# A decoder layer on eight cores: where the squared decay is computed, and the order of VectorE's scans, copies and normalisation

## The diff under test

ScalarE squares the decay of all four blocks in one operation per tile, in place of four products on GpSimd. ScalarE no longer copies the convolution's output of blocks 2 and 3 to bf16, nor squares half of x; VectorE does both. The scan of the fourth block of the tile before moves ahead of the third projection. In own tiles the scans, copies and products are reordered, and x is normalised two tiles ahead instead of one.

```diff
 # TensorE: pe_ss waits for s_xsq alone, pe_G for s_lxb alone
 # ScalarE, act_lru, block j
                     if t >= 2:
-                        h.wait_ge(s_a2, g - 7)
+                        h.wait_ge(s_scan, g - 7)
                     h.activation(out=ab[p][:, j, 0:W], in_=trb[g % 2][:, 0:W], func=AF.Exp, scale=SM(S_HCLA, j),
                                  bias=SM(S_HCLA, j)).then_inc(s_a, 1)
-                    if j < 2:
-                        h.wait_ge(s_c, g + 3)
-                        h.wait_ge(s_i, g + 1)
-                        h.activation(out=lxb[g % 2][:, 0:W], in_=PS[3 + (g + 2) % 3][:, 0:W],
-                                     func=AF.Copy).then_inc(s_lxa, 1)
...
-                if 3 <= t and t + 3 < NT:
-                    n = t + 3
-                    h.wait_ge(d_xb[n % 3], 16 * (n // 3 + 1))
-                    h.wait_ge(s_sx, n)
-                    for i in (2, 3):
-                        h.activation(out=xsq[:, 2 * i:2 * i + 2, 0:TW[n]], in_=xT[n % 3][:, 2 * i:2 * i + 2, 0:TW[n]],
-                                     func=AF.Square).then_inc(s_xsqA, 1)
...
-                h.wait_ge(s_a2, 4 * t + 4)
+                h.wait_ge(s_a, 4 * t + 4)
+                if t > 0:
+                    h.wait_ge(s_u, 4 * t)
+                h.activation(out=omb[:, :, 0:W], in_=ab[p][:, :, 0:W], func=AF.Square).then_inc(s_a2, 1)
+                h.wait_ge(s_a2, t + 1)
 # VectorE, dve_xsq: all four parts for every tile
-            if n >= 6 and i >= 2:
-                return
 # VectorE, dve_lru, own tiles
                     dve_st(h, t, 0)
+                    dve_lx(h, t, 2)
                     dve_scan(h, t - 1, 0)
                     dve_cin(h, t, 0)
                     dve_st(h, t, 1)
+                    dve_lx(h, t, 3)
                     dve_scan(h, t - 1, 1)
                     dve_cin(h, t, 1)
                     dve_st(h, t, 2)
-                    if n < NT:
-                        dve_hT(h, n)
                     dve_scan(h, t - 1, 2)
                     dve_st(h, t, 3)
+                    dve_cin(h, t, 2)
+                    dve_cin(h, t, 3)
                     dve_scan(h, t - 1, 3)
-                    dve_cin(h, t, 2)
...
-                    dve_cin(h, t, 3)
...
                         dve_gc(h, n, 2)
+                        if n + 1 < NT:
+                            dve_hT(h, n + 1)
                         dve_gc(h, n, 3)
 # VectorE, dve_lru, tiles before the own ones
                 dve_st(h, t, 0)
+                dve_lx(h, t, 2)
...
+                dve_lx(h, t, 3)
                 dve_st(h, t, 1)
...
-                if n == OWN0:
-                    dve_hT(h, n)
...
                 dve_scan(h, t - 1, 2)
+                dve_scan(h, t - 1, 3)
                 nx = t + 2 if t < 2 else t + 3
+                dve_zx(h, n, 2)
                 if n < OWN0:
                     dve_xsq(h, nx, 0)
-                dve_zx(h, n, 2)
                 dve_lx(h, n, 0)
...
                 dve_lx(h, n, 1)
-                dve_scan(h, t - 1, 3)
                 if KV(t, 1) is not None:
                     dve_kv(h, KV(t, 1))
+                if n + 1 == OWN0:
+                    dve_hT(h, OWN0)
                 if n == OWN0:
-                    for j in range(4):
+                    for j in range(3):
                         dve_gc(h, n, j)
+                    dve_hT(h, n + 1)
+                    dve_gc(h, n, 3)
 # GpSimd, pool_lru
-                for j in range(4):
-                    h.wait_ge(s_a, 4 * t + j + 1)
-                    if t > 0:
-                        h.wait_ge(s_u, 4 * (t - 1) + j + 1)
-                    h.tensor_tensor(out=omb[:, j, 0:W], in0=ab[t % 2][:, j, 0:W], in1=ab[t % 2][:, j, 0:W],
-                                    op=ALU.mult).then_inc(s_a2, 1)
```

More of the change, by code:

```diff
@@ L151, in build_nc @@
             sem(n) for n in ("s_kv", "s_kvA", "s_kvD", "s_xsm", "s_ssm", "s_lnm", "s_rsm", "s_mT"))
[L153 to L156, removed]
+        s_xsq, s_sx, s_ln_x, s_rsb, s_hT, s_wgA, s_wgD = (
+            sem(n) for n in ("s_xsq", "s_sx", "s_lnx", "s_rsb", "s_hT", "s_wgA", "s_wgD"))
+        s_z, s_zx, s_zh, s_c, s_lxb, s_r, s_i, s_th, s_ti, s_a, s_a2, s_sqh, s_sq, s_st, s_u, s_scan, s_hst = (
+            sem(n) for n in ("s_z", "s_zx", "s_zh", "s_c", "s_lxb", "s_r", "s_i", "s_th", "s_ti", "s_a", "s_a2", "s_sqh",
                              "s_sq", "s_st", "s_u", "s_scan", "s_hst"))
@@ L249, in pe_ss @@
             W = TW[n]
[L250 to L254, removed]
+            h.wait_ge(s_xsq, 4 * n + 4)
             if n == 4:
@@ L284, in pe_G @@
             W, g = TW[t], 4 * t + j
-            if j < 2:
-                h.wait_ge(s_lxb, 2 * t + j + 1)
-            else:
-                h.wait_ge(s_lxa, 2 * t + j - 1)
+            h.wait_ge(s_lxb, g + 1)
             if j == 0:
@@ L547, in dve_hT @@
             h.wait_ge(s_rsb, t + 1)
-            h.wait_ge(s_xsq, 24 + 2 * (t - 6) + 2)
-            h.wait_ge(s_xsqA, 2 * (t - 6) + 2)
+            h.wait_ge(s_xsq, 4 * t + 4)
             for i in range(4):
@@ L623, in dve_lru @@
                                             op0=ALU.mult, op1=ALU.mult).then_inc(s_dgD, 1)
-                    dve_cin(h, t, 3)
[L625 to L628, removed]
-                        dve_zx(h, n, 2)
[L630 to L635, removed]
+                        continue
+                    dve_zx(h, n, 0)
+                    dve_zx(h, n, 1)
+                    dve_lx(h, n, 0)
+                    dve_zx(h, n, 2)
+                    dve_gc(h, n, 0)
+                    dve_lx(h, n, 1)
+                    dve_zx(h, n, 3)
+                    dve_gc(h, n, 1)
+                    dve_gc(h, n, 2)
+                    if n + 1 < NT:
+                        dve_hT(h, n + 1)
+                    dve_gc(h, n, 3)
                     if t + 3 < NT:
```

## What the kernel has to compute

```python
h = rms_norm(x, mix_norm_g)
lru_x, lru_gate, conf_a, conf_b = jnp.split(h @ w_in, 4, axis=-1)      # four blocks of 512 channels
lru_x = causal_dwconv(lru_x, lru_conv_w, lru_conv_b)                    # 4 taps
# rg_lru, by channel and position:
r = sigmoid(lru_x @ w_a + b_a);  i = sigmoid(lru_x @ w_x + b_x)         # 8 heads of 64
log_a = -8.0 * r * softplus(-lam)
a = exp(log_a)                                                          # the decay
u = sqrt(-expm1(2.0 * log_a)) * (i * lru_x)                             # sqrt(1 - a*a)
h[s] = a[s] * h[s-1] + u[s]                                             # the scan
y_lru = h * gelu(lru_gate)
c = conf_a * sigmoid(conf_b);  c = silu(layer_norm(causal_dwconv(c)))   # 31 taps
x = x + concat([y_lru, c]) @ w_out
# then cross-attention into 256 memory tokens, a gated FFN with a 3-tap convolution, a final norm
```

## Baseline

| | |
|---|---|
| time, median of 3 | 1482.2 us (lowest 1481.83) |
| the profiled execution: its time, and the span of its slowest core | 1481.61 us, 1480.1 us |
| busy, share of the span: PE, DVE, ACT, POOL | 85%, 60%, 45%, 23% |
| all scans of 512, 480 and 416 positions, 64 of them | 124.4 us busy, 1943 ns mean |
| chain that ended last | PE 68%, DVE 10%, issue 8%, ACT 7% |

### Profiler output for the unedited kernel

One profiled execution on the slowest core, in us unless ns is written; L12 is line 12 of the kernel. 1 busy time (PEld: TensorE's weight loads), 2 busy tenths in 40 slices (PEclk: granted clock), 3 DMA queues, 4 the chain that ended last, 5 costly groups with the idle time before them and its releaser, 6 DMA issues.

```text
span 1480.1 us, 21864 instructions; the slowest of 8 cores (1468.7 to 1480.1 us)
## 1 busy us (share of the span) xinstructions
PE 1261.1 (85%) x6760; PEld 653.3 (44%) x6760; DVE 891.1 (60%) x1440; ACT 665.2 (45%) x1142; POOL 345.4 (23%) x411
## 2 busy tenths in 40 slices
PE   3778667769899799998889978999999999999874
PEld 1223223224444455554445544555555555555431
DVE  4686777777676623443456556655666656666555
ACT  1768666756574634422655444222222222223452
POOL 3447453433257500000334540000010100100000
PEclk9888878879999999999999999999999999999987
DMA  9737482320200092006000254006060140500027
GB/s 121 104 58 113 59 114 27 37 33 1 34 14 2 5 207 75 1 15 100 1 1 2 32 83 58 1 1 86 1 86 1 19 68 1 86 1 1 29 64 136
DMA packets 54447, 69.46 MB, mean 47 GB/s; under 512 B 1856, under 2 KB 44992, under 8 KB 54336
## 3 DMA queue, kind: packets, MB, share of 16 engines
q0 software_dynamic: 43552, 51.12, 24.8%
q1 hardware_dynamic: 10784, 16.95, 5.0%
HBM read 110.80 MB, written 8.39 MB: 81 GB/s over the span
## 4 chain that ended last, share of the span: by engine, by line
PE 68%; DVE 10%; issue 8%; ACT 7%; DMA 3%; POOL 2%; DVEq 0%; ACTq 0%; POOLq 0%
PE ps L180 66%; DVE mx L1106 1%; DVE RX L803 1%; DMA WS<-w_in 1%; DMA WS<-w_q 1%; ACT RX L433 1%; ACT KVR L1278 1%; DVE WS L1313 1%; PE ps L293 1%; DVE XTB L553 1%; PE ps L297 1%; POOL XTB L1479 1%; DVE RX L523 1%; ACT RX L438 1%; DMA XTB<-xT 1%
## 5 line engine op out<-in xcount | busy, mean ns | idle before, releaser
L180 PE MATMUL ps<-WS,XTB 128*128 128x410 bf16 x1270 | 249.3, 344 | 55.5 <-DVE WS L1313 31.8
L180 PE MATMUL ps<-WS 128*128 128x410 bf16 (+1 forms) x1398 | 258.6, 340 | 10.9 <-DMA WS<-w_q 6.3
L180 PE MATMUL ps<-XTB,WS 128*128 128x416 bf16 (+2 forms) x1024 | 219.4, 366 | 11.7 <-DVE WS L577 7.4
L1273 ACT ACTIVATE KVR<-ps,pvs 128x410 f32<-128x410 f32 x120 | 82.9, 691 | 312.7 <-PE ps L180 312.5
L180 PEld LDWEIGHTS ps<-WS,XTB 128*128 128x128 bf16 x1270 | 123.1, 99 | 166.1 <-issue 76.3
L180 PEld LDWEIGHTS ps<-WS 128*128 128x128 bf16 x1398 | 136.9, 98 | 122.7 <-issue 18.5
L180 PE MATMUL ps<-MIXR,WS 128*128 128x410 bf16 (+2 forms) x992 | 185.0, 332 | 0.0
L180 PE MATMUL ps<-TMP,WS 128*128 128x410 bf16 (+1 forms) x864 | 166.8, 339 | 3.7 <-DVE RX L1125 3.7
L180 PEld LDWEIGHTS ps<-XTB,WS 128*128 128x128 bf16 x1024 | 100.1, 101 | 119.2 <-issue 39.5
L180 PE MATMUL ps<-TMP 128*128 128x512 bf16 (+5 forms) x340 | 98.5, 406 | 55.6 <-DVE RX L535 54.5
L1313 DVE TENSOR_TENSOR WS<-KVR,ps 128x410 bf16<-128x410 f32 x120 | 69.0, 575 | 113.1 <-ACT KVR L1278 110.1
(11 more groups left out here) (155 smaller groups left out, 1454.6 us busy)
## 6 DMA issues: line engine op xcount, KB each, us to landing
WS<-w_up POOLq DMA_DIRECT2D x24, 512.0 KB, 11.9
XTB<-xT POOLq DMA_DIRECT2D x22, 512.0 KB, 10.4
RX<-xT SPq DMA_DIRECT2D x5, 1640.0 KB, 28.9
y<-RX SPq DMA_DIRECT2D x16, 410.0 KB, 6.2
XTB<-w_down POOLq DMA_DIRECT2D x6, 1024.0 KB, 21.2
XTB<-xT POOLq DMA_DIRECT2D x10, 416.0 KB, 8.6
WS<-w_kv POOLq DMA_DIRECT2D x4, 1024.0 KB, 11.6
WS<-w_in POOLq DMA_DIRECT2D x4, 512.0 KB, 14.7
```

The source lines that it names most:

```text
L180: ins = h.matmul(out, l, r, start=(i == 0), stop=(i == len(pairs) - 1))
L1273: h.activation(out=acc[k % 4], in_=PS[k % 3][:, 2:2 + TU], func=AF.Identity, scale=P("fcw", 48 + hc), bias=P("fcb", hc)).then_inc(s_aff, 1)
```

## On the chip

Change in run time: -2.4%.

The changed kernel takes 1447.7 us (median of 4, 1445.5 to 1448.7) against 1482.2 us before (median of 3): a ratio of 0.976, with a 95% interval of 0.974 to 0.978. Executions in which one die of the chip, or both, ran at a lower granted clock, and so longer, are left out of every time and ratio here. The profiled execution spans 1444.0 us on its slowest core.

The account below looks back on a forecast made before the run. No engine full: a scan held beside GpSimd's products sets the steady tiles' period. Gains of 26 us (tiles 4 to 10), about 2 for each of four own tiles and 4 at the end, less 4, make 34: 1448 us, range 1430 to 1468.

Parts of the forecast that it names:

- The held scan: Steady tiles: a scan held 7.87 us instead of 1.27 sets the period; freeing it gives 26 us over tiles 4 to 10.
- all the squares of a tile on GpSimd: GpSimd in the recurrence stage: the change takes 2.03 us of squares per tile from it.
- The scalings: Tiles 7 to 10: scalings stay behind the copies and meet GpSimd's products, 2.68 us against 1.13 alone; 4 us gained per tile.
- ScalarE loses as much as it gains: ScalarE, per tile: two copies (0.6 each) and two squares (1.88) go, one four-block square near 2.09 comes; no loss.
- The normalised x: Own tiles: its 4.8 us just before its matmuls leaves the path, about 2 us each for four tiles.
- The end of the stage: End of the recurrence stage, where GpSimd's diagonals precede its squares: 4 us gained.
- VectorE's added work: VectorE in the recurrence stage: about 2.7 us more per tile, going into its waits; 4 us taken off the gain.
- The feared other side: VectorE falls behind, scans meet products in every tile, 17 tiles lose up to 2 us: 1500 us; no chance of its own.

## Review

### Why the prediction was right in its sum and wrong in one of its terms

The main cause of the gain is that VectorE's fourth scan of each tile no longer runs into GpSimd's four products. Before, eight fourth scans per core lasted 2.1 to 7.9 us instead of 1.3, and TensorE waited 50.6 us (core 6) for the product behind them in tiles 5 to 11. After, none is held and 20.5 us of that wait are left. With the scan moved up alone, nothing else changed, the kernel took 1457 us of 1484.5. With only the squares given to ScalarE it took 1450.8, and no scan was held: the trace shows GpSimd beginning its products just after the scan has ended, in the old order. That the later start is what frees the scan there is read from this timeline; no run delays the products without moving work. With the whole change but the scan left in its old place, a tile whose scan got through took 18.6 us and one whose scan was held took 26.7. Either edit removes the hold of the fourth scan, so their gains don't add.

Point by point:

- *The held scan sets the period of the steady tiles, and moving it frees them.* Right. Of 26 us forecast for it, 36.8 came: 4.6 for the first of these tiles (3 forecast), 14.6 for the two tiles without scalings (7 forecast) and 17.6 for the next four. The two tiles went down to 18.4 us each with TensorE busy for 17.6, that is, its wait for the held scan went, and the half clock behind it. One reading was wrong on the way: I took 2.03 us for all the squares of a tile on GpSimd. Those are the two that ran straight behind the products; the other two ran later (1.04 and 1.09), and GpSimd lost 4.6 us per tile (345.4 us busy before, 267.8 after, over 17 tiles).
- *The scalings stay behind and now meet the products, so the four tiles with them give 4 us each.* Right in mechanism and size: 17.6 us for 16. With the scalings moved ahead of the products those tiles gave 13.9 us more.
- *ScalarE loses as much as it gains.* Right, nearly: 665.2 us busy before, 658.8 after.
- *The normalised x, computed two tiles ahead, leaves TensorE's path and gives about 2 us for each of four own tiles.* This is the step that failed. The four own tiles took 5.1 us more, not 8 less. There was hardly anything to gain on that path: over these tiles of the kernel before (core 6), TensorE waited 0.2 us for the normalised x (second row) and 7.4 us for the products of the convolution branch (first row; us in total, times, longest):

```profile
PE ps L180 <- DVE WS L577: 7.4, 4, 3.0
...
PE ps L180 <- DVE XTB L553: 0.2, 1, 0.2
```

  With x normalised one tile ahead again and all else changed, 0.5 us of the 7.4 were left, the own tiles took 121.1 us instead of 134.8, and the kernel 1434.3 us instead of 1447.7 (0.967 and 0.976 of the kernel before, each measured beside it). So the rest of the change gives those tiles 8.6 us (129.7 to 121.1), and this part takes 13.7. The 3.8 us of normalisation were not removed from VectorE's order. They moved next to the 2.1 us of squares, ahead of the tile's first product, and TensorE waits for that product every 34 us and falls below full clock behind it. I took an operation to be off the path as soon as its own reader came later, and did not ask what stood behind it in VectorE's order.
- *The end of the stage gives 4 us, as GpSimd's diagonals no longer precede its squares.* The size was near (5.4 us), the reason was not: with the squares alone on ScalarE this last stretch stayed at 22.7 us of 23.1. It came with VectorE's new order, in which the last products of the convolution branch precede the fourth scan. What TensorE waited for there was the last of these products, on core 6 for 6.9 us before (first row) and 2.0 after (second row). That order was not tried by itself.

```profile
PE ps L180 <- DVE WS L577: 6.9, 1, 6.9
PE ps L180 <- DVE WS L559: 2.0, 1, 2.0
```

  With the squares alone on ScalarE the stretch before it, tile 15, fell from 33.4 to 30.6.
- *VectorE's added work costs 4 us.* No run takes it by itself. In the steady tiles it went mostly into waits, as VectorE is busy for 15.2 of 18.4 us there; but TensorE waited 5.3 us in tiles 5 to 11 for the bf16 copies that VectorE now makes.

The sum came out right, 34 us forecast and 34.5 measured, by luck, because two errors cancelled: the freed scan was worth 11 us more than forecast, and the own tiles 13 us less; the 4 us taken off for VectorE did not show as such, and the first tiles moved by less than 1 us in sum. The feared other side, in which VectorE falls behind until scans meet the products again, did not come: no scan over 2 us on any core. Its price was also not added up right: 17 tiles at 2 us are 34 us, which makes 1516 us and not 1500.

### What to carry to other kernels

Look for a VectorE operation that takes several times its usual time beside a run of GpSimd products, and count what waits behind it. The cure here was order or time, not speed: moving the operation out of that run, or letting the run begin later, though that gave another engine more to do and cost TensorE a wait of 1.9 us for it in each of the two tiles looked at. When a long operation is moved earlier, read what now stands behind it in its engine's order: here 3.8 us of normalisation, moved ahead by a tile, cost 13 us.

### What the runs showed of the hardware

The hold is longer than one GpSimd instruction. In the kernel before, GpSimd ran four products, a copy and two squares one behind the other; a scan issued 0.27 us after the first began lasted 7.87 us and ended 1.1 us after the second square, so it was held until about the end of that square. In the tile before, in front of the same seven operations, a scan issued 0.14 us after the first got in behind the four products, and then the copy took 1.17 us for 0.19:

```profile
234.98 4.93 POOL L717 TENSOR_TENSOR RX<-RX 128x512 f32<-128x512 f32 x4
235.12 5.91 DVE L523 TENSOR_TENSOR_SCAN RX<-RX 128x512 f32<-128x512 f32 x1
239.85 1.17 POOL L731 COPY TMP<-TMP 128x12 bf16<-128x12 bf16 x1
```

In the changed kernel with the scan left in its old place, a scan issued 0.47 us after a run of four began was held for all four (5.55). Another in that kernel, 0.69 us after such a run began, was held only for the first product (1.69), and then GpSimd's run took 5.91 us for 4.93. What decides where VectorE gets in stays open. The Trainium skill, page "SBUF — State Buffer", section "SBUF: two separate sides", says that a VectorE operation with two SBUF inputs and a GpSimd operation that reads SBUF lock a shared port pair, which whoever starts first holds for the whole instruction. The 1.69 us scan agrees with it. The 5.55, 5.91 and 7.87 us scans wait for several instructions of GpSimd in a row, and there the measurement decides.

The scalings, with one SBUF input in bf16, are held as scans are: 2.68 to 6.13 us a pair for 1.13. A copy from PSUM is not: in tile 7 of the changed kernel (core 6) one that ran inside GpSimd's run took 0.68 us, as elsewhere:

```profile
210.37 0.68 DVE L526 CAST TMP<-ps 128x512 bf16<-128x512 f32 x1
```

A short wait cost TensorE more than its length. Tile 8 of the changed kernel took 5.4 us more than tile 7, of which 2.62 are the wait for the first product; the rest is longer busy time (20.4 us for 17.6), at a granted clock of 0.86 against 1.00. After that wait five matmuls took 2.40 us for 1.34, at a granted clock of 0.50, half of full speed.
